# Two plain tile pairs in place of four ahead of the Strassen blocks of each feed-forward

## Chip, cores, metric

One core of a Trainium2 chip (trn2). The time is the device time of one execution in microseconds (us), the median of the runs; lower is better.

## What is computed

Two blocks of a transformer on one sequence of 1024 tokens and width 1024, in float32. The first is two layers of four kinds of attention; the second is a feed-forward, a mixer (a gated linear recurrence beside a neighbourhood attention) and another feed-forward. The change touches the two feed-forwards alone:

```python
D_FF = 2816
FFN_RES = 0.5

def _swiglu(h, w_gu, w_down):
    g, u = jnp.split(h @ w_gu, 2, axis=-1)
    return (jax.nn.silu(g) * u) @ w_down

# in second_block
x = x + FFN_RES * _swiglu(_rmsnorm(x, norm_ffn1[l]), w_ffn1_gu[l], w_ffn1_down[l])
...
x = x + FFN_RES * _swiglu(_rmsnorm(x, norm_ffn2[l]), w_ffn2_gu[l], w_ffn2_down[l])
```

## The kernel before

Everything is held transposed: the channels lie on the 128 partitions, the 1024 tokens along the columns. A product in float32 is made of three matmuls of 16-bit parts, as each operand is split into a high part (float16, clipped) and a low part (bfloat16, the rest): high by high, high by low, low by high (`product`, L1182 to L1186, so lines 1184, 1185 and 1186 are the three matmuls). Tensors by name in the profile: `residual` is XT, `operand` is XP (the split input), `arena` a large buffer with many uses, `ffn_extra` EX, `panel_raw` RAW and `panel_parts` WP (weight panels, loaded and split), `stats` STAT (its second half is ROOT), `pair` all of PSUM.

The first product of a feed-forward has 22 tile pairs: for each f, 128 channels of g and 128 of u. It comes in two forms.

**Plain pairs** (f < PLAIN_F, four before the change). Four tiles in turn j (g and u of two f), each of 2 halves of the tokens by 8 tiles of the depth by 3 matmuls = 48 matmuls of 128x512. GpSimd splits each panel (`panel`, L966 and L967). VectorE's `plain_pair` (L2572) multiplies g by ROOT, waits for ScalarE's Silu (`plain_silu`, L1923), multiplies by u, by ROOT, and splits the result. The rms sum of squares (`plain`, L1204, four float32 matmuls) stands on TensorE between the third and the fourth tile; VectorE's `variance` (L2182) frees the bank for the fourth, ScalarE's `inverse_root` (L1743) and VectorE's `refine` make ROOT of it.

**Strassen blocks** (the other f, 18 before). One f is a 2x2 by 2x2 product: g and u by the two halves of the depth, by the two halves of the tokens. `block` (L1510) makes 7 products in Winograd's form, each of 4 tiles of the depth by 3 matmuls = 12, in place of 8. Three of the seven token operands are quarters of the plain input in XP (B11, B21, B22); four are sums, made in place in the quarters Q11, Q12, Q21, Q22 of XT by `term_sum` (L2562) and split into T1, T3, T2 and T4:
- T1 of Q11 and T3 of Q12: ScalarE copies the high part (`term_part`, L1945), VectorE clips it and makes the rest (`term_split`, L2588, signals `term_ready`).
- T2 of Q22 and T4 of Q21: ScalarE copies, VectorE clips (`term_clip`), GpSimd makes the rest (`term_rest`, L1070, L1073, signals `term_ready_pool`). T4 takes the place of a quarter of XP (B12), so its copy waits for the last plain tile.

The weights of a block need four sums (`weight_sum` on VectorE, L2593) and seven splits: ScalarE copies the high part (`weight_part`, L1928), GpSimd clips it and makes the rest (`weight_rest`, L1062, lines 1066 and 1068). Both parts of the raw weights come by one DMA of 1 MB (L882), one block into EX, the next into RAW; the sums of all blocks share one buffer, so the first sum of a block waits until GpSimd has six of the seven weights of the block before. VectorE evicts a block in nine steps (`evict`, L2607), of which 6 to 8 and the split (`keep_block`) are issued ahead of the next block's first step; ScalarE keeps the first product (`first_copy`, L1949, into S1C) and makes the Silu of the two halves (`gate_silu`).

TensorE waits in block 0, besides for the weights, for T2 (product 1), T1 (product 2), T3 (product 3) and T4 (product 6), and in every block for eviction step 0 at product 3, for the first copy at product 4, for steps 1 and 2 at product 5 (products are counted from 0). The next block takes the other half of PSUM.

All queues run in the order in which they are written out, with no planner. GpSimd: panels of the plain tiles; T2's rest; the seven weights of block 0; T4's rest; then the weights of the other blocks. ScalarE before: root, Silu of pair 0, weight 0 of block 0, copies T1, T3, T2, Silu of pair 1, weights 1 to 4, Silus of pairs 2 and 3, weights 5 and 6, T4, then for each block the first copy, five weights of the next, a Silu, two weights, a Silu. VectorE before: the sums of Q11 and Q12, variance, refinement, pair 0, the sums of Q22 and Q21, pair 1, four weight sums of block 0, clip of T2, split of T1, pair 2, split of T3, pair 3, clip of T4, then the blocks: step 0, the four weight sums of the next block, steps 1 to 5. SP: the panels of all plain turns, then the raw weights of block 0 (once seven squares are added, as they lie in the same buffer), block 1, and so on; then the panels of the second product.

In block 0 the first copy waited for both of GpSimd's rests, T2 and T4 (`act.wait_ge(term_ready_pool, 2 * idx)`), as did the weights from the tenth on.

Of the kernel before, what the change touches and what calls it, by code (L numbers as in the profile page):

```python
# [28 lines left out]
ALU = mybir.AluOpType  # L29
# [19 lines left out]
PLAIN_F = 4  # L49
# [336 lines left out]
def build(nc, io):  # L386
    ctx = ExitStack()
    with ctx:
# [99 lines left out]
        S1C = [XT[:, 3584 + HALF * n:3584 + HALF * (n + 1)] for n in range(2)]  # L488
        U2, U3, FACT = XT[:, 4608:5120], XT[:, 5120:5632], XT[:, 5632:6656]
        SILH = [XT[:, 6656:7168], XT[:, 7168:7680]]  # L490
# [1226 lines left out]
        def _(act):  # L1717
# [198 lines left out]
            def ffn(idx):  # L1916
# [11 lines left out]
                def weight_part(b, i):  # L1928
# [6 lines left out]
                    if q >= NSLOTS:  # L1935
                        act.wait_ge(product_done, 7 * block_of(idx, 0) + q - NSLOTS + 1)
                    elif 5 <= q < 9:
                        j = 2 if panel_slot(f"gu{idx}", 2) == (q - 5) // 2 else 3
                        act.wait_ge(tile_ready[j], tiles_before(f"gu{idx}", PLAIN_F // 2, j))
                    elif q >= 9:  # L1940
                        act.wait_ge(term_ready, 2 * idx)
                        act.wait_ge(term_ready_pool, 2 * idx)
# [6 lines left out]
                def first_copy(b):  # L1949
                    n = block_of(idx, b)  # L1950
                    act.wait_ge(product_done, 7 * n + 1)
                    if b == 0:
                        act.wait_ge(term_ready, 2 * idx)
                        act.wait_ge(term_ready_pool, 2 * idx)
# [9 lines left out]
                weight_part(0, 0)  # L1964
# [3 lines left out]
                for i in range(1, 5):  # L1968
                    weight_part(0, i)
# [174 lines left out]
        def _(dve):  # L2144
# [415 lines left out]
            def ffn(idx):  # L2560
# [6 lines left out]
                term_sum(Q12, Q22, Q12, 10, 9)  # L2567
# [39 lines left out]
                def evict(b, step):  # L2607
# [4 lines left out]
                    if step == 0:  # L2612
                        dve.wait_ge(first_kept, g + 1)
                        dve.wait_ge(product_done, 7 * g + 2)
                        m = tt(U2, b2, s1, ALU.add)
# [18 lines left out]
                    elif step == 7:  # L2634
                        dve.wait_ge(evicted, n + 7)
                        dve.wait_ge(half_silu, 2 * g + 1)
                        m = tt(FACT[:, 0:HALF], b2, SILH[0], ALU.mult)
                    else:
                        dve.wait_ge(half_silu, 2 * g + 2)
                        m = tt(FACT[:, HALF:T], b4, SILH[1], ALU.mult)  # L2640
                    m.then_inc(evicted, 1)

                def keep_block(b):
# [3 lines left out]
                    chained(tt(FACT, FACT, ROOT, ALU.mult))  # L2647
                    t = slice((PLAIN_F + b) * T, (PLAIN_F + b + 1) * T)
                    split(AP_[0][:, t], AP_[1][:, t], FACT, act_split)

                plain_pair(0)
                term_sum(Q22, Q22, Q11, 11, 10)
# [6 lines left out]
                plain_pair(2)  # L2659
                term_split(B_T3, Q12, 2)  # L2660
                plain_pair(3)
# [451 lines left out]
```

## Time and profile before

| | us |
|---|---|
| median of 3 runs (3359.84 to 3367.77) | 3361.15 |
| the profiled execution | 3359.11 |
| its span | 3356.9 |
| TensorE matmul busy (x18771) | 3228.9 |
| VectorE busy (x2813) | 1800.6 |
| GpSimd busy (x1352) | 1807.8 |
| ScalarE busy (x2104) | 1130.8 |

The profiled execution's own time is 2.2 us above its span and 2.0 us below the median. The first feed-forward begins near 1130 us of the span, with its Strassen blocks from 1222.8 to near 1567; those of the second run from 2782.5 to near 3126. A row of the timeline gives the start, the length, the engine, the line, and in brackets how long the engine stood idle before it and what released it. Matmuls overlap, so that their length says little and the distance of their starts much.

### The profile page before, as it was taken

The numbers are of one execution on the slowest core, as the hardware profiler recorded it, in microseconds if no ns is written. First come the engines' busy times: TensorE is split into PE (matmuls) and PEld (weight loads), VectorE is DVE, ScalarE is ACT, GpSimd is POOL, SyncE is SP. The second block draws the span as 40 slices with busy tenths as digits, with TensorE's granted clock in tenths as the row PEclk, the third lists the DMA queues.
The fourth block names the chain that finished last, engine by engine and source line by source line (L and its number), as shares of the span: only waits on it lengthen the run. The fifth ranks groups of instructions, "written<-read, shape, count | busy, mean of one in ns | idle before, by whom it ended". The sixth has DMA issues, their size and how long they took to land.

```text
span 3356.9 us, 47704 instructions
## 1 busy us (share of the span) xinstructions
PE 3228.9 (96%) x18771; PEld 1658.1 (49%) x19068; DVE 1800.6 (54%) x2813; ACT 1130.8 (34%) x2104; POOL 1807.8 (54%) x1352
## 2 busy tenths in 40 slices
PE   8999998999999789999999999999999998999999
PEld 4555653655565334444445545555555443444444
DVE  4365558136546867664112476666675687766200
ACT  1434422233341523332002455555554342333000
POOL 4555752445665267775333465555565538777332
PEclk9999999999999989999999999999999999999999
DMA  3112112113021211112222111111112121111312
GB/s 132 40 51 64 55 61 92 50 40 76 27 88 45 82 44 63 54 60 97 68 69 90 34 53 53 56 53 47 35 53 95 45 104 44 63 60 42 108 51 79
DMA packets 59275, 211.70 MB, mean 63 GB/s; under 512 B 7344, under 2 KB 7728, under 8 KB 58544
## 3 DMA queue, kind: packets, MB, share of 16 engines
q1 hardware_dynamic: 54304, 191.34, 17.5%
q10 hardware_dynamic: 4752, 17.30, 1.3%
q8 instruction: 154, 2.52, 0.3%
q14 instruction: 65, 0.53, 0.1%
HBM read 181.36 MB, written 20.97 MB: 60 GB/s over the span
## 4 chain that ended last, share of the span: by engine, by line
PE 90%; DVE 5%; issue 2%; ACT 2%; POOL 1%; DMA 0%; DVEq 0%; SPq 0%; ACTq 0%; POOLq 0%
PE pair L1186 26%; PE pair L1184 26%; PE pair L1185 23%; PE pair L1404 3%; PE pair L1373 3%; PE pair L1385 2%; DVE arena L2158 2%; PE pair L1622 1%; PE pair L1648 1%; PE pair L1633 1%; PE pair L1576 1%; DVE residual L2158 1%; DVE stats L2158 1%; PE pair L1204 1%; PE pair L1362 0%
## 5 line engine op out<-in xcount | busy, mean ns | idle before, releaser
L1184 PE MATMUL pair<-operand,panel_parts 128*128 128x512 f16 x1808 | 690.7, 382 | 45.0 <-DVE operand L2158 27.6
L966 POOL TENSOR_SCALAR panel_parts<-panel_raw 128x1024 f16<-128x1024 f32 (+3 forms) x204 | 209.3, 1026 | 927.2 <-issue 657.1
L1186 PE MATMUL pair<-operand,panel_parts 128*128 128x512 f16 x1808 | 688.1, 381 | 8.4
L1185 PE MATMUL pair<-operand,panel_parts 128*128 128x512 bf16 x1648 | 627.8, 381 | 0.0
L1184 PE MATMUL pair<-arena,panel_parts 128*128 128x512 f16 (+1 forms) x1248 | 470.9, 377 | 8.7 <-issue 4.4
L967 POOL TENSOR_TENSOR panel_parts<-panel_raw,panel_parts 128x1024 bf16<-128x1024 f32 (+3 forms) x204 | 469.4, 2301 | 17.0
L1186 PE MATMUL pair<-arena,panel_parts 128*128 128x512 f16 (+1 forms) x1248 | 470.1, 377 | 4.6
L1003 POOL TENSOR_SCALAR arena<-arena,row_inv 128x256 f32<-128x256 f32 (+7 forms) x256 | 343.6, 1354 | 236.3 <-DVE row_inv L2224 235.9
L1185 PE MATMUL pair<-arena,panel_parts 128*128 128x512 bf16 (+2 forms) x1160 | 436.6, 376 | 0.0
L1184 PEld LDWEIGHTS pair<-operand,panel_parts 128*128 128x128 f16 x1808 | 177.3, 98 | 278.7 <-issue 93.9
L2161 DVE SCALAR_TENSOR_TENSOR residual<-pair,residual 128x1024 f32<-128x1024 f32 (+1 forms) x64 | 61.2, 957 | 420.1 <-PE pair L1186 392.1
L1186 PEld LDWEIGHTS pair<-operand,panel_parts 128*128 128x128 bf16 x1808 | 177.5, 98 | 215.8 <-issue 4.1
L1139 POOL TENSOR_SCALAR arena<-arena,row_inv 128x384 f32<-128x384 f32 (+1 forms) x128 | 188.5, 1483 | 161.0 <-DVE row_inv L2822 161.0
L1185 PEld LDWEIGHTS pair<-operand,panel_parts 128*128 128x128 f16 x1808 | 177.7, 98 | 176.9 <-issue 7.7
L1835 ACT ACTIVATE arena<-arena,neg_max 128x256 f32<-128x256 f32 (+7 forms) x256 | 155.8, 610 | 324.0 <-DVE neg_max L2205 323.6
L2205 DVE CUSTOM_DVE_ANT_0 arena<-pair,arena 128x256 f32<-128x256 f32 (+7 forms) x256 | 133.8, 559 | 146.6 <-PE pair L1373 79.8
L2158 DVE TENSOR_TENSOR arena<-arena 128x1024 f32<-128x1024 f32 (+3 forms) x143 | 199.3, 1394 | 22.3 <-ACT arena L2065 10.6
L1184 PEld LDWEIGHTS pair<-arena,panel_parts 128*128 128x128 f16 x1248 | 122.0, 98 | 164.6 <-issue 29.7
L1186 PEld LDWEIGHTS pair<-arena,panel_parts 128*128 128x128 bf16 x1248 | 122.2, 98 | 144.2 <-issue 0.6
L1185 PEld LDWEIGHTS pair<-arena,panel_parts 128*128 128x128 f16 x1248 | 122.2, 98 | 132.2 <-issue 3.4
L2158 DVE TENSOR_TENSOR residual<-pair,residual 128x512 f32<-128x512 f32 (+1 forms) x168 | 116.5, 711 | 89.4 <-PE pair L1186 78.2
L1737 ACT ACTIVATE arena<-pair 128x512 f32<-128x512 f32 (+2 forms) x210 | 99.4, 503 | 158.5 <-PE pair L1186 130.0
(300 smaller groups left out, 5949.8 us busy)
## 6 DMA issues: line engine op xcount, KB each, us to landing
panel_raw<-in_wl SPq DMA_DIRECT2D x58, 512.0 KB, 3.6
panel_raw<-in_wm SPq DMA_DIRECT2D x56, 512.0 KB, 3.5
ffn_extra<-in_wgu SPq DMA_DIRECT2D x18, 1024.0 KB, 5.0
panel_raw<-in_wgu SPq DMA_DIRECT2D x18, 1024.0 KB, 5.1
panel_raw<-in_wdn SPq DMA_DIRECT2D x32, 512.0 KB, 3.5
residual<-residual_spill SPq DMA_DIRECT2D x31, 512.0 KB, 7.0
residual_spill<-residual ACTq DMA_DIRECT2D x24, 512.0 KB, 2.6
panel_raw<-in_wgu SPq DMA_DIRECT2D x16, 512.0 KB, 3.6
```

What stands on the lines that cost most here:

```text
L966: chained(nc.gpsimd.tensor_scalar(hi[:, c], RAW[:, s, c], HI_MAX, -HI_MAX, ALU.min, ALU.max))
L967: nc.gpsimd.tensor_tensor(lo[:, c], RAW[:, s, c], hi[:, c], ALU.subtract).then_inc(panel_split[s], 1)
L1003: nc.gpsimd.tensor_scalar(p, p, RI[:, b:b + 1], None, ALU.mult).then_inc(slot_scaled, 1)
L1139: nc.gpsimd.tensor_scalar(p, p, RI[:, b:b + 1], None, ALU.mult).then_inc(mix_scaled, 1)
L1184: nc.tensor.matmul(out, stat[0], mov[0], start=first, stop=False, skip_group_check=skip)
L1185: nc.tensor.matmul(out, stat[0], mov[1], start=False, stop=False, skip_group_check=skip)
L1186: return nc.tensor.matmul(out, stat[1], mov[0], start=False, stop=last, skip_group_check=skip)
L1373: m = nc.tensor.matmul(out[:, c:c + w], q_of(s, u), k_of(s, u)[:, c:c + w], start=True, stop=True)
L1404: m = nc.tensor.matmul(OUTL[u.h * HD:(u.h + 1) * HD, (i // 2) * P:(i // 2 + 1) * P], v_of(s, u, kt), PTL[g][:, c0:c0 + P], start=j == 0, s ...
L1835: nc.scalar.activation(p, p, ACT.Exp, bias=NM[:, b:b + 1], scale=-1.0, accum_out=RS[:, b:b + 1]).then_inc(slot_probs, 1)
L2158: return V_.tensor_tensor(out, a, b, op)
L2205: m = V_.tensor_tensor_reduce(out=probs_of(n, s, u), in0=score_cols(s, u), in1=bias_of(s, u), scale=-1.0, scalar=3e38, op0=ALU.add, op1=AL ...
```

## The change

PLAIN_F goes from 4 to 2: one turn of four plain tiles in each feed-forward, and 20 Strassen blocks. Some buffers of the blocks lie elsewhere in XT: SILH, FACT and U3 now in quarters Q21 and Q22 (S1C and U2 stay where they were), so that the first copy and the weights from the tenth on wait for `term_ready` alone, and eviction step 0 of block 0 for T2's rest. On ScalarE weight 0 moves behind the Silu of pair 1. On VectorE the sum of Q12 moves from ahead of the variance to behind pair 0; pairs 2 and 3 are gone. FACT is now two strips, so its operations take a view with one more dimension.

```diff
-PLAIN_F = 4
+PLAIN_F = 2
...
-        S1C = [XT[:, 3584 + HALF * n:3584 + HALF * (n + 1)] for n in range(2)]
-        U2, U3, FACT = XT[:, 4608:5120], XT[:, 5120:5632], XT[:, 5632:6656]
-        SILH = [XT[:, 6656:7168], XT[:, 7168:7680]]
+        S1C = [X4[:, 3, HALF:T], X4[:, 4, 0:HALF]]
+        U2, U3, SILH = X4[:, 4, HALF:T], X4[:, 5, HALF:T], [X4[:, 6, HALF:T], X4[:, 7, HALF:T]]
+        FACT = X4[:, 5:7, 0:HALF]
...
                     elif q >= 9:
                         act.wait_ge(term_ready, 2 * idx)
-                        act.wait_ge(term_ready_pool, 2 * idx)
                     copy(WSLOT[q % NSLOTS][0], weight_source(b, i)).then_inc(weight_hi, 1)
...
                     if b == 0:
                         act.wait_ge(term_ready, 2 * idx)
-                        act.wait_ge(term_ready_pool, 2 * idx)
...
                 plain_silu(0)
-                weight_part(0, 0)
                 for home, q, n in ((B_T1, Q11, 9), (B_T3, Q12, 10), (B_T2, Q22, 11)):
                     term_part(home, q, n)
                 plain_silu(1)
-                for i in range(1, 5):
+                for i in range(5):
                     weight_part(0, i)
...
                 term_sum(Q11, Q12, Q11, 9, 8)
-                term_sum(Q12, Q22, Q12, 10, 9)
                 variance(SILP[0], f"rms{idx}", 0, 3, D, 1e-6)
...
                         dve.wait_ge(product_done, 7 * g + 2)
+                        if b == 0:
+                            dve.wait_ge(term_ready_pool, 2 * (idx - 1) + 1)
                         m = tt(U2, b2, s1, ALU.add)
...
-                        m = tt(FACT[:, 0:HALF], b2, SILH[0], ALU.mult)
+                        m = tt(FACT[:, 0], b2, SILH[0], ALU.mult)
...
-                        m = tt(FACT[:, HALF:T], b4, SILH[1], ALU.mult)
+                        m = tt(FACT[:, 1], b4, SILH[1], ALU.mult)
...
-                    chained(tt(FACT, FACT, ROOT, ALU.mult))
+                    chained(tt(FACT, FACT, ROOT.rearrange("p (a c) -> p a c", a=2), ALU.mult))
                     t = slice((PLAIN_F + b) * T, (PLAIN_F + b + 1) * T)
-                    split(AP_[0][:, t], AP_[1][:, t], FACT, act_split)
+                    hi, lo = (v[:, t].rearrange("p (a c) -> p a c", a=2) for v in AP_)
+                    split(hi, lo, FACT, act_split)
 
                 plain_pair(0)
+                term_sum(Q12, Q22, Q12, 10, 9)
                 term_sum(Q22, Q22, Q11, 11, 10)
...
                 term_split(B_T1, Q11, 1)
-                plain_pair(2)
+                if PLAIN_F > 2:
+                    plain_pair(2)
                 term_split(B_T3, Q12, 2)
-                plain_pair(3)
+                if PLAIN_F > 2:
+                    plain_pair(3)
                 term_clip(B_T4, 4).then_inc(term_clipped, 1)
```

## Rows read from the trace of the kernel before

**Rows 1.** The page: the chain that ended last, share of the span by engine.

```profile
PE 90%; DVE 5%; issue 2%; ACT 2%; POOL 1%; DMA 0%; DVEq 0%; SPq 0%; ACTq 0%; POOLq 0%
```

**Rows 2.** Stretches: us, busy (instructions) of PE, PEld, DVE, ACT, POOL; granted clock, DMA.

```profile
1181.30:1222.70 41.40, 41.24 (x191) 18.81 (x192) 29.63 (x19) 10.22 (x10) 24.02 (x13) 1.00 0.18 64
...
1278.10:1568.00 289.90, 288.53 (x1319) 131.43 (x1344) 195.70 (x252) 87.06 (x155) 211.01 (x215) 1.00 0.17 58
...
1230.60:1234.00 3.40, 0.14 (x1) 0.00 (x0) 2.21 (x3) 2.08 (x4) 1.59 (x2) 1.00 0.00 0
1234.00:1245.90 11.90, 0.00 (x0) 0.00 (x0) 6.92 (x7) 2.93 (x4) 8.65 (x6) 0.51 0.25 88
1245.90:1251.20 5.30, 5.26 (x13) 1.95 (x14) 3.74 (x4) 2.19 (x4) 3.83 (x4) 0.50 0.01 2
...
2803.80:2807.60 3.80, 3.75 (x9) 1.35 (x10) 3.73 (x4) 1.27 (x3) 2.42 (x3) 0.50 0.00 0
```

**Rows 3.** Timeline of TensorE: rms sum, fourth tile, product 3, block 1, both feed-forwards.

```profile
1166.23 1.88 PE L1204 MATMUL pair<-stats,ones 128*128 128x512 f32 x4
1170.99 0.39 PE L1184 MATMUL pair<-operand,panel_parts 128*128 128x512 f16 x1 [2.89 <-DVE arena L2182]
...
1245.94 0.59 PE L1184 MATMUL pair<-arena,ffn_extra 128*128 128x512 f16 x1 [15.20 <-DVE residual L2158]
...
1258.90 0.38 PE L1184 MATMUL pair<-operand,panel_parts 128*128 128x512 f16 x1
...
2727.38 1.88 PE L1204 MATMUL pair<-stats,ones 128*128 128x512 f32 x4
...
2803.85 0.59 PE L1184 MATMUL pair<-arena,ffn_extra 128*128 128x512 f16 x1 [13.41 <-DVE residual L2158]
...
2816.10 0.38 PE L1184 MATMUL pair<-operand,panel_parts 128*128 128x512 f16 x1
```

**Rows 4.** Timeline of VectorE in the first feed-forward.

```profile
1169.72 1.21 DVE L2182 TENSOR_SCALAR arena<-pair 128x1024 f32<-128x1024 f32 x1
...
1178.36 1.23 DVE L2158 TENSOR_TENSOR arena<-pair,arena 128x1024 f32<-128x1024 f32 x1 [1.19 <-ACT arena L1926]
...
1182.75 7.26 DVE L2158 TENSOR_TENSOR residual<-residual 128x2048 f32<-128x2048 f32 x2
...
1201.41 1.23 DVE L2158 TENSOR_TENSOR arena<-pair,arena 128x1024 f32<-128x1024 f32 x1 [10.27 <-ACT arena L1926]
...
1208.26 0.68 DVE L2158 TENSOR_TENSOR arena<-ffn_extra 128x512 f32<-128x512 f32 x1
...
1212.24 6.04 DVE L2158 TENSOR_TENSOR arena<-residual,arena 128x2048 bf16<-128x2048 f32 x1
...
1239.54 0.68 DVE L2586 TENSOR_SCALAR operand<-operand 128x2048 f16<-128x2048 f16 x1
```

**Rows 5.** The chain that ended last, in order of time: the sum of Q11.

```profile
1164.47 2.30 DVE residual L2158
```

**Rows 6.** Timeline of ScalarE: weight 0 and the first copy of block 0.

```profile
1193.98 0.63 ACT L1737 ACTIVATE ffn_extra<-ffn_extra 128x512 f16<-128x512 f32 x1 [15.72 <-DMA ffn_extra<-in_wgu]
...
1244.47 0.60 ACT L1737 ACTIVATE residual<-pair 128x512 f32<-128x512 f32 x1 [8.65 <-POOL operand L1073]
```

**Rows 7.** The page: DMA issues, count, KB each, median us to landing.

```profile
ffn_extra<-in_wgu SPq DMA_DIRECT2D x18, 1024.0 KB, 5.0
```

**Rows 8.** Timeline of GpSimd: T2's rest, weight 0, T4's rest, block 1's first weight.

```profile
1211.68 4.45 POOL L1073 TENSOR_TENSOR arena<-residual,arena 128x2048 bf16<-128x2048 f32 x1 [5.15 <-DVE arena L2586]
1216.10 2.65 POOL L1066 TENSOR_SCALAR ffn_extra<-ffn_extra 128x512 f16<-128x512 f16 x1
1218.84 1.15 POOL L1068 TENSOR_TENSOR ffn_extra<-ffn_extra 128x512 bf16<-128x512 f32 x1
...
1240.30 4.05 POOL L1073 TENSOR_TENSOR operand<-residual,operand 128x2048 bf16<-128x2048 f32 x1 [1.76 <-DVE operand L2586]
1245.67 0.61 POOL L1066 TENSOR_SCALAR panel_parts<-panel_parts 128x512 f16<-128x512 f16 x1 [1.32 <-ACT panel_parts L1737]
```

## The prediction

> **What bounds the kernel now.** I read the chain that ended last first: TensorE has 90% of it, VectorE 5% [rows 1]. That is a mean over stages, so the stretches around the first feed-forward come next [rows 2]. Two things are to be seen there. In the plain tiles TensorE takes 192 matmuls in 41.40 us, and in sixteen later Strassen blocks 1344 in 289.90 us, both 0.2157 us each with hardly a gap: those stages are TensorE's. A matmul's "busy" of 0.38 us is pipeline depth; only starts count. A plain pair has 96 matmuls (20.7 us), a block 84 (18.12 us). But between them TensorE stands: the order of its starts [rows 3] shows 15.20 us idle inside block 0 of the first feed-forward and 13.41 us in the second, after which the granted clock is 0.50 (1.2 GHz) for 5.3 and 3.8 us [rows 2]; it was 1.00 at the start of the idle time and 0.51 in the rest of it. So block 0 must be read from what it waits for. Its operands are made by a chain VectorE, ScalarE, GpSimd [rows 4 to 8], and whoever shortens the plain part must ask whether that chain still fits behind it.
>
> **The plain sum.** The cut removes four tiles per feed-forward (41.4 us) and adds two blocks (36.2 us): 5.2 us less each, 10.4 us in all, as long as TensorE never waits longer. Beside TensorE the two blocks cost nothing: in a stretch of sixteen, VectorE is busy 195.7/16 = 12.2 us and GpSimd 13.2 us per 18.1 us [rows 2]. Bytes loaded are the same. VectorE loses two plain pairs, GpSimd and SP four panels.
>
> **The new start, first feed-forward.** Times are from the span's start.
> - Q12's sum leaves the front. The rms sum starts at 1166.23 and takes 1.88 us [rows 3]; the variance behind it takes 1.21 us and ends at 1169.4 where it ended at 1170.9 [rows 4], since VectorE no longer comes to it late. The fourth plain tile starts 1.5 us sooner, and TensorE is out of plain work at 1169.4 + 10.4 = 1179.8. In the second feed-forward the rms sum itself ended at 2729.26 [rows 3], so this gives 0.2 us only.
> - VectorE from there: refinement and pair 0, 11.8 us (1170.93 to 1182.75 [rows 4]); three term sums, now all behind pair 0, at 2.30 us alone [rows 5], 6.9 us. Two took 7.26 us before because a GpSimd panel ran beside them; that panel is gone. Pair 1: one product, 1.2 us for the Silu, four operations to the split's end (1178.36 to 1182.75), 6.8 us. The 10.27 us that VectorE waited for that Silu [rows 4] go: ScalarE sat in front of it on a weight copy whose load came late [rows 6]. SP now comes to the load without the four panels ahead of it, at 1164.5, when the squares are added; 1 MB lands in 5.0 us [rows 7], the copy is wanted at 1190: I cost it at nothing, and the load would have to take 20 us more to show. Block 1's load, behind it on SP, has as much time. Four weight sums (0.69 each) 2.8, the clip of T2 (0.68) 0.7. Together, with a signal's 0.1, 29.1 us: GpSimd can start T2's rest at 1198.5.
> - GpSimd does T2's rest before any weight of block 0: 4.45 us, then clip 2.65 and rest 1.15 of the first weight [rows 8], 8.4 us with gaps. Product 0 can start at W = **1206.9**. TensorE idles 27.1 us. In the second feed-forward W = 2730.5 + 37.5 = 2768.0.
> - Product 0 runs at half clock (+2.2 us, the mean of half of 5.3 and of 3.8), products 1 to 4 follow; product 3 no longer waits for T4, as the first copy may now write before T4's rest is through. TensorE is ready for product 5 at W + 15.5.
> - Product 5 needs eviction steps 1 and 2. VectorE issues them behind the four weight sums of block 1, and these wait for GpSimd's sixth weight of block 0, since both blocks' sums share one buffer. Weight 1 takes 4.6 us beside T3's split (0.61 and 1.15, behind a rest of 2.2 and a clip of 0.6), weights 2 to 5 take 1.82 each (0.61 + 1.15 and gaps): W + 11.9. The first two sums then alternate with the seventh weight until W + 14.9; GpSimd goes on to T4's rest, 4.05 us [rows 8], and the third sum is behind it. Two sums and two eviction steps later it is W + 22.2. So a **new wait of 6.7 us** stands before product 5. In the old wait the row that starts 3.4 us into it is at half clock [rows 2], so I count a second slow start, another 2.2 us; its bounds are 0 and 2.7 us (half of 5.3).
> - Block 0 ends at W + 22.2 + 2.2 + 5.2 = W + 29.6.
>
> **Why I let T4's rest block the sums.** Trace: T1's rest on VectorE lasts 6.04 us from 1212.24 [rows 4] beside T2's rest on GpSimd, which ends at 1216.13 [rows 8]; what is left behind that is 2.15 us, its length alone. GpSimd's clip just behind it took 2.65 us where one alone takes 0.61. They take turns; they don't share. No row has a short sum behind a 4 us operation, so its bounds are 0 us and 4.05 us; I take the upper, as T1's rest is the nearest row. The Trainium skill, "SBUF — State Buffer", Who interferes with whom, says the same in general: a VectorE operation with two SBUF inputs and a GpSimd one that reads SBUF exclude each other for the whole instruction, whoever issues first. That rule speaks against this change, by some 13 us over both feed-forwards; were the ports merely shared in proportion, the sum would be the rival's below.
>
> **Sum.** Before, block 0 ended at 1258.90 and 2816.10 [rows 3]. After, two more blocks (36.2 us) follow its end: 1206.9 + 29.6 + 36.2 - 1258.9 = +13.8 us, and 2768.0 + 29.6 + 36.2 - 2816.1 = +17.7 us (the second saves less since its Silu wait was shorter). Together +31.5 us. The profiled execution took 3359.11 us and would take 3390.6; the median of the runs is 2.0 us above it, 3361.15, so I give **3393 us**, slower.
>
> **What hides what.** ScalarE's T4 copy, the weight copies and the first copy's new wait lie in TensorE's idle 27 us. The added wait of eviction step 0 for T2's rest costs nothing: T2's rest precedes weight 0 on GpSimd. ScalarE waited 8.65 us for T4's rest before its first copy [rows 6]; that goes, and what is late next is weight 0, then product 5. The new buffer homes change no size.
>
> **Rivals.**
> 1. *Turns are kinder* (0.23): GpSimd's T4 rest comes behind the four sums, or shares. Sums end at W + 16.4, product 5 starts at W + 17.8, the clock holds, block 0 ends at W + 23.0: +7.2 and +11.1, 18.3 us, 3379. For it: nothing shows the case itself. With GpSimd's 8.4 us before W at their lengths alone (4.05 + 0.61 + 1.15), 2.5 us less each, 13 us remain, 3374; only its lower end comes within 0.3%.
> 2. *The preparation is hidden* (0.07): faster. The stalls go (15.2 + 2.6 and 13.4 + 1.9 us), the starts gain 1.5 and 0.2, the matmuls 10.4: 45.2 us, 3316. It needs weight 0 when the plain tiles end, at 1179.8. It decides at 1193.1 (2750.3 in the second): with weight 0 ready sooner than that, the change wins; without the wait before product 5, at 1199.7. Against it: VectorE alone is busy until 1195, in steps that each wait for the last, and not one of them can start before the rms sum ends.
> 3. *GpSimd's lost lead* (0.10): it had block 1's weights begun 13 us ahead of that block (1245.7 [rows 8] against 1258.9), and would now have them 8 us ahead. If VectorE's sums of blocks 1 and 2 are late too, 3 to 6 us more in each feed-forward: 3402. Against: 5 us of GpSimd's 18 are free in each block.
> That the change does something other than it says I give nothing: the constant alone sets 20 blocks.
>
> **Numbers.** My forecast has 0.60. Measurement can tell this kernel's change from none at about 0.3%, 10 us. Faster by more 0.07 (rival 2); within 0.08 (the low end of rival 1 and a front that is 5 us shorter than I count); slower by more 0.85. The range runs from rival 1 with part of its low end, 3372, to rival 3, 3402; rival 2 is left out.
>
> **What would show it.** Right: TensorE idle near 27 us before block 0's first product in both feed-forwards, then 6 to 7 us before product 5, put down to VectorE; no wait of 13 to 15 us before product 3; the third weight sum of block 1 at over 4 us; the fourth plain tile 1.5 us earlier in the first feed-forward; a block still 18.1 us. Wrong: product 5 following product 4 at once (rival 1), a first wait under 14 us (rival 2), or a gap in each later block (rival 3).

## The result and the profile after

The changed kernel takes **3391.65 us**, median of 4 runs (3389.5 to 3393.58), beside 3360.51 us for the kernel before on the same chip: ratio 1.0088, 95% interval 1.007 to 1.0105. It is slower by some 30 us, 0.9%; 3393 us was forecast. The profiled execution took 3390.85 us, its span is 3389.1.

The chain that ended last, share of the span by engine; it answers to [rows 1]:

```profile
PE 92%; DVE 4%; POOL 2%; ACT 1%; issue 1%; DMA 0%; DVEq 0%; ACTq 0%; POOLq 0%
```

TensorE's share has risen while the kernel got slower, and the share tells nothing of why. GpSimd's went from 1% to 2%, a hint of where to look. The stretches (us, then busy time and instructions of PE, PEld, DVE, ACT and POOL, then the granted clock and the DMA share) answer to [rows 2]:

```profile
1180.30:1207.80 27.50, 0.23 (x2) 0.00 (x0) 25.61 (x19) 10.43 (x11) 8.54 (x4) 0.58 0.00 0
1207.80:1213.00 5.20, 5.15 (x15) 1.98 (x16) 3.16 (x2) 0.34 (x1) 5.03 (x4) 0.60 0.00 0
1213.00:1222.90 9.90, 9.90 (x47) 4.30 (x44) 4.18 (x4) 1.71 (x4) 9.57 (x10) 1.00 0.08 7
1222.90:1228.80 5.90, 0.09 (x1) 0.00 (x0) 5.87 (x5) 1.36 (x3) 5.82 (x4) 0.73 0.41 167
1228.80:1235.80 7.00, 6.91 (x24) 2.78 (x25) 1.93 (x3) 2.30 (x4) 6.67 (x9) 0.74 0.01 2
1290.00:1580.00 290.00, 289.16 (x1330) 128.81 (x1329) 211.81 (x250) 85.31 (x153) 204.33 (x218) 1.00 0.17 56
```

TensorE is empty for 27.5 us while VectorE works nearly all of it, and again for 5.9 us while VectorE and GpSimd both are full. Behind them come stretches with a granted clock of 0.60 and 0.74. The long stretch of blocks is as before, at a granted clock of 1.00. TensorE's timeline (start, us, engine, line, operation, names, shapes, count, idle time before and what ended it) answers to [rows 3]:

```profile
1166.80 1.88 PE L1204 MATMUL pair<-stats,ones 128*128 128x512 f32 x4
1170.00 0.39 PE L1184 MATMUL pair<-operand,panel_parts 128*128 128x512 f16 x1 [1.32 <-DVE arena L2179]
...
1207.85 0.61 PE L1184 MATMUL pair<-operand,ffn_extra 128*128 128x512 f16 x1 [27.32 <-POOL ffn_extra L1068]
...
1228.89 0.58 PE L1184 MATMUL pair<-operand,panel_parts 128*128 128x512 f16 x1 [5.91 <-DVE pair L2155]
...
1235.81 0.38 PE L1184 MATMUL pair<-operand,panel_parts 128*128 128x512 f16 x1
...
2742.55 1.88 PE L1204 MATMUL pair<-stats,ones 128*128 128x512 f32 x4
...
2783.25 0.60 PE L1184 MATMUL pair<-operand,ffn_extra 128*128 128x512 f16 x1 [26.97 <-POOL ffn_extra L1068]
...
2804.29 0.58 PE L1184 MATMUL pair<-operand,panel_parts 128*128 128x512 f16 x1 [5.13 <-DVE pair L2155]
...
2811.97 0.38 PE L1184 MATMUL pair<-operand,panel_parts 128*128 128x512 f16 x1
```

The first product of block 0 waits for GpSimd, product 5 for VectorE, block 1 starts at 1235.81 and 2811.97. VectorE's timeline answers to [rows 4]: the three term sums, the clip of T2 (two instructions in one row, the second is T1's), T1's rest, and the four weight sums of block 1:

```profile
1181.76 6.94 DVE L2155 TENSOR_TENSOR residual<-residual 128x2048 f32<-128x2048 f32 x3
...
1198.41 1.29 DVE L2582 TENSOR_SCALAR arena<-arena 128x2048 f16<-128x2048 f16 x2
1199.73 6.03 DVE L2155 TENSOR_TENSOR arena<-residual,arena 128x2048 bf16<-128x2048 f32 x1
...
1219.35 1.02 DVE L2155 TENSOR_TENSOR arena<-panel_raw 128x512 f32<-128x512 f32 x1 [3.35 <-POOL panel_parts L1068]
1220.40 1.53 DVE L2155 TENSOR_TENSOR arena<-arena,panel_raw 128x512 f32<-128x512 f32 x1
1221.96 4.43 DVE L2155 TENSOR_TENSOR panel_raw<-panel_raw 128x512 f32<-128x512 f32 x1
1226.32 1.09 DVE L2155 TENSOR_TENSOR arena<-panel_raw,arena 128x512 f32<-128x512 f32 x1
```

GpSimd's timeline in the same stretch answers to [rows 8]: T2's rest and weight 0, and T4's rest.

```profile
1199.18 4.44 POOL L1073 TENSOR_TENSOR arena<-residual,arena 128x2048 bf16<-128x2048 f32 x1 [37.77 <-DVE arena L2582]
1203.59 2.65 POOL L1066 TENSOR_SCALAR ffn_extra<-ffn_extra 128x512 f16<-128x512 f16 x1
1206.33 1.47 POOL L1068 TENSOR_TENSOR ffn_extra<-ffn_extra 128x512 bf16<-128x512 f32 x1
...
1221.34 4.50 POOL L1073 TENSOR_TENSOR operand<-residual,operand 128x2048 bf16<-128x2048 f32 x1
```

The two timelines side by side show the point: a sum that takes 0.69 us alone (the experiment const shows it so) starts 0.62 us into T4's rest, takes 4.43 us, and ends 0.55 us behind it.

**Where the time went.** The rms sum is the last thing ahead of the start that both kernels do alike. From it to block 1's first product the kernel before took 1258.90 - 1166.23 = 92.67 us and 2816.10 - 2727.38 = 88.72 us [rows 3], the changed one 69.01 and 69.42, and then it has two blocks more (36.26 us): +12.60 and +16.96 us. The rest of 32.2 us between the spans: 0.57 us lay ahead of the first rms sum already, 2.0 between block 1 of the first feed-forward and the second rms sum, 0.1 behind block 1 of the second.

### The profile page after: what moved, and what is told of

The parts are those of the page before. It is cut to its first block, busy times and chain, and to the rows that moved or that the text cites. A ratio compares the mean times of both kernels' runs of the same rounds, so it can differ in the third digit from the quotient of the medians.

```text
span 3389.1 us, 48055 instructions
## 1 busy us (share of the span) xinstructions
PE 3241.2 (96%) x19020; PEld 1651.3 (49%) x19020; DVE 1841.4 (54%) x2857; ACT 1149.3 (34%) x2140; POOL 1814.3 (54%) x1392
## 4 chain that ended last, share of the span: by engine, by line
PE 92%; DVE 4%; POOL 2%; ACT 1%; issue 1%; DMA 0%; DVEq 0%; ACTq 0%; POOLq 0%
PE pair L1184 26%; PE pair L1185 25%; PE pair L1186 25%; PE pair L1404 3%; PE pair L1373 3%; PE pair L1385 2%; PE pair L1622 1%; PE pair L1648 1%; DVE arena L2155 1%; PE pair L1633 1%; PE pair L1576 1%; DVE residual L2155 1%; PE pair L1204 1%; PE pair L1362 0%; POOL ffn_extra L1066 0%
## 5 line engine op out<-in xcount | busy, mean ns | idle before, releaser
L1184 PE MATMUL pair<-operand,panel_parts 128*128 128x512 f16 x1696 | 650.8, 384 | 53.3 <-DVE operand L2155 26.9
L966 POOL TENSOR_SCALAR panel_parts<-panel_raw 128x1024 f16<-128x1024 f32 (+3 forms) x196 | 197.9, 1010 | 869.9 <-issue 612.3
L1185 PE MATMUL pair<-operand,panel_parts 128*128 128x512 bf16 x1696 | 648.6, 382 | 0.0
L1186 PE MATMUL pair<-operand,panel_parts 128*128 128x512 f16 x1696 | 648.1, 382 | 0.0
L1184 PE MATMUL pair<-arena,panel_parts 128*128 128x512 f16 (+1 forms) x1264 | 476.7, 377 | 8.9 <-issue 4.4
L1185 PE MATMUL pair<-arena,panel_parts 128*128 128x512 bf16 (+1 forms) x1264 | 475.9, 376 | 0.0
L1186 PE MATMUL pair<-arena,panel_parts 128*128 128x512 f16 (+1 forms) x1264 | 475.9, 376 | 0.0
L967 POOL TENSOR_TENSOR panel_parts<-panel_raw,panel_parts 128x1024 bf16<-128x1024 f32 (+3 forms) x196 | 446.9, 2280 | 16.3
L1184 PEld LDWEIGHTS pair<-operand,panel_parts 128*128 128x128 f16 x1696 | 166.6, 98 | 275.2 <-issue 96.0
L1186 PEld LDWEIGHTS pair<-operand,panel_parts 128*128 128x128 bf16 x1696 | 166.7, 98 | 204.2 <-issue 6.6
L1185 PEld LDWEIGHTS pair<-operand,panel_parts 128*128 128x128 f16 x1696 | 166.9, 98 | 165.4 <-issue 10.3
L2155 DVE TENSOR_TENSOR arena<-arena 128x1024 f32<-128x1024 f32 (+3 forms) x139 | 189.0, 1359 | 22.2 <-ACT arena L2062 10.5
L2155 DVE TENSOR_TENSOR residual<-pair,residual 128x512 f32<-128x512 f32 (+1 forms) x184 | 127.2, 709 | 74.4 <-PE pair L1186 63.4
L2155 DVE TENSOR_TENSOR pair<-pair,residual 128x512 f32<-128x512 f32 x120 | 84.0, 700 | 129.0 <-PE pair L1186 127.6
```

The lines of the kernel that those rows point to most:

```text
L966: chained(nc.gpsimd.tensor_scalar(hi[:, c], RAW[:, s, c], HI_MAX, -HI_MAX, ALU.min, ALU.max))
L967: nc.gpsimd.tensor_tensor(lo[:, c], RAW[:, s, c], hi[:, c], ALU.subtract).then_inc(panel_split[s], 1)
L1184: nc.tensor.matmul(out, stat[0], mov[0], start=first, stop=False, skip_group_check=skip)
L1185: nc.tensor.matmul(out, stat[0], mov[1], start=False, stop=False, skip_group_check=skip)
L1186: return nc.tensor.matmul(out, stat[1], mov[0], start=False, stop=last, skip_group_check=skip)
L2155: return V_.tensor_tensor(out, a, b, op)
```

## Experiments

Whole times differ from run to run by about as much as some of the parts that are looked for: the first rms sum starts anywhere from 1162.24 to 1168.82 us in these profiles, though nothing ahead of it was edited. So beside each ratio (to the kernel before, on the same chip) this table has the length from the rms sum's start to block 1's first product in both feed-forwards, and the length of block 1. Among the kernels with two pairs only clipown's interval lies clear of the changed kernel's, among those with four only f4both's of f4's; what sets the others apart from these two is read from the lengths, which are from one profile of each kernel.

```
kernel     pairs  median us  ratio (95% interval)      to block 1    block 1
before       4    3360.5     1                         92.67  88.72  18.13 18.13
f4           4    3340.36    0.9951 (0.9934-0.9968)    80.54  79.10  18.13 18.13
f4own        4    3342.47    0.9946 (0.9929-0.9962)    78.99  79.30  18.13 18.13
f4pieces     4    3336.59    0.9933 (0.992-0.9947)     75.27  75.04  20.58 22.26
f4steps      4    3336.21    0.9931 (0.9917-0.9944)    73.81  73.61  21.26 22.95
f4both       4    3330.63    0.9911 (0.9895-0.9928)    73.83  73.83  18.74 18.74
after        2    3391.65    1.0088 (1.007-1.0105)     69.01  69.42  18.13 18.13
const        2    3390.76    1.0094 (1.0077-1.0111)    70.67  70.13  18.13 18.13
own          2    3382.42    1.0072 (1.0055-1.0089)    62.48  62.14  18.96 18.97
pieces       2    3389.12    1.0094 (1.0077-1.0111)    67.84  66.25  18.41 19.09
clip         2    3381.14    1.0059 (1.0042-1.0076)    64.40  63.73  18.47 18.13
clipown      2    3377.22    1.0047 (1.003-1.0064)     59.02  59.24  19.32 19.09
wfirst       2    3390.24    1.0089 (1.0072-1.0106)    68.17  69.00  18.46 18.13
need         2    3381.31    1.0063 (1.0049-1.0077)    61.84  62.52  18.53 18.37
```

With two pairs, 36.26 us have to be added to "to block 1" before it is held against a row with four.

### The two halves of the change: f4 and const

f4, from the changed kernel:

```diff
-PLAIN_F = 2
+PLAIN_F = 4
```

> The changed kernel with four plain pairs again (twenty of Strassen's): the new homes, the new order of ScalarE and the added waits stay. My theory (the cost lies in the plain work that is gone as cover, and the homes and order are a help by themselves): the wait before the first product of Strassen's, 27.3 and 27.0 us in the changed kernel, falls to under 4 us; the one of 15 us before product 3 of the kernel before does not come back; product 5 still waits some 5 us; about 9 us less per feed-forward than the kernel before, some 3342 us, so a time below both kernels. Rival (the homes and the order cost time by themselves, GpSimd's weights losing their lead over the blocks): at or over the kernel before, 3360 to 3370 us. Rival (they do nothing): 3360 us, with the waits of the kernel before.

Measured: 3340.36 us. (With four plain pairs there are 18 Strassen blocks, not the twenty that the expectation names.) In place of 15.20 us TensorE waits 0.53 us before product 3, and 3.65 us before product 5, in the second feed-forward too. TensorE's timeline of f4, product 5 and block 1:

```profile
1234.69 0.58 PE L1184 MATMUL pair<-operand,panel_parts 128*128 128x512 f16 x1 [3.65 <-DVE pair L2155]
...
1242.78 0.38 PE L1184 MATMUL pair<-operand,panel_parts 128*128 128x512 f16 x1
```

Block 1 starts 12.13 and 9.62 us sooner after the rms sum than before. Product 0 follows the plain tiles with no wait. The homes (where the buffers lie, and with them what the first copy waits for) and the order of the queues pay by themselves, 17 us by the medians, and both rivals fall. Which of the two pays was not taken apart.

const, from the kernel before, with guards on the pairs that are gone:

```diff
-PLAIN_F = 4
+PLAIN_F = 2
```

> The kernel before with two plain pairs in place of four and nothing else of the change: old homes, old order. My theory: the first product of Strassen's waits some 26 us as in the changed kernel, since the same chain (variance, root, halves, T2's rest) ends it; product 3 waits some 9 us more, where the changed kernel waited 5.9 and 5.1 before product 5; 3385 to 3395 us, near the changed kernel. Rival (the new homes and order are worth nothing, or cost): under 3385 us. Rival (they are worth what they are worth with four pairs, 18 us): over 3400 us.

Measured: 3390.76 us, level with the changed kernel. Its TensorE timeline:

```profile
1208.39 0.61 PE L1184 MATMUL pair<-operand,ffn_extra 128*128 128x512 f16 x1 [23.30 <-POOL ffn_extra L1068]
...
1227.20 0.59 PE L1184 MATMUL pair<-arena,ffn_extra 128*128 128x512 f16 x1 [8.07 <-DVE residual L2158]
```

The first wait is 2.7 us shorter than the 26 that I expected (24.64 us in the second feed-forward), product 3's is 8.07 and 9.21, and product 5 does not wait. So the same homes and order are worth 17 us behind four pairs (21.8 by the lengths of the table) and next to nothing behind two (2.4 by the lengths, nothing by the medians). The constant costs 33 us without them and 51 us with them (3391.65 - 3340.36); the lengths give 31.9 and 51.3. What the new order gives at product 3 it takes at product 5, and Q12's sum, behind pair 0 now, lies on VectorE's chain: product 0 comes 41.05 us after the rms sum's start where it comes 39.57 us after it here. In const the four sums come when T4's rest is through, and VectorE's timeline has the third at its length alone:

```profile
1229.68 0.69 DVE L2158 TENSOR_TENSOR panel_raw<-panel_raw 128x512 f32<-128x512 f32 x1
```

### The wait before product 5: own, pieces, f4own

own, from the changed kernel: block 1's sums need no longer wait for block 0's sixth weight.

```diff
+        S_ODD = arena(7168, 3 * HALF)
...
-            v = S_EARLY if PLAIN_F + b < 9 else S_LATE
+            v = S_LATE if PLAIN_F + b >= 9 else S_ODD if b % 2 else S_EARLY
...
-                        if b > 0:
+                        if PLAIN_F + b > 9:
                             dve.wait_ge(weight_lo, 7 * (g - 1) + 6)
+                        elif b > 1:
+                            dve.wait_ge(weight_lo, 7 * (g - 2) + 6)
```

> The changed kernel, with a sum buffer of its own for every second early block, so that block 1's weight sums wait for block -1's reader and no longer for product 5 or 6 of block 0's. My theory: VectorE makes block 1's sums in its idle time ahead of or between the products, the wait of 5.9 and 5.1 us before product 5 goes or shrinks to what T4's rest leaves, with the half-speed stretch behind it; 5 to 16 us less than the changed kernel. Rival (the wait belongs to T4's rest on GpSimd and the third sum behind it, 4.43 us where it takes 0.69 alone, whoever owns the buffer): no change within 2 us.

Measured: 3382.42 us; product 5's wait is gone, and a remainder of 1.33 and 0.56 us stands before product 6, which starts at 1226.72 when T4's rest is through (1226.62). VectorE's timeline of own has the sums ahead of T4's rest (1222.55 there), the third 0.98 us long:

```profile
1215.73 1.01 DVE L2156 TENSOR_TENSOR arena<-panel_raw 128x512 f32<-128x512 f32 x1
1216.78 1.53 DVE L2156 TENSOR_TENSOR arena<-arena,panel_raw 128x512 f32<-128x512 f32 x1
1218.34 0.98 DVE L2156 TENSOR_TENSOR panel_raw<-panel_raw 128x512 f32<-128x512 f32 x1
```

Block 1 starts 6.53 and 7.28 us sooner and is itself 0.8 us longer; some 12 us in both feed-forwards, of which the medians show 9 and the ratios 5. By the lengths the theory held, and the rival, no change within 2 us, did not.

pieces, from the changed kernel: T4's rest as four instructions.

```diff
-                    nc.gpsimd.tensor_tensor(lo, q, hi, ALU.subtract).then_inc(term_ready_pool, 1)
+                    if n == 0:
+                        nc.gpsimd.tensor_tensor(lo, q, hi, ALU.subtract).then_inc(term_ready_pool, 1)
+                        return
+                    for k in range(4):
+                        m = nc.gpsimd.tensor_tensor(lo[:, k], q[:, k], hi[:, k], ALU.subtract)
+                    m.then_inc(term_ready_pool, 1)
```

> The changed kernel with T3's and T4's rest on GpSimd in four instructions each in place of one (T2's stays whole). Theory A (a short VectorE instruction that is issued behind a running GpSimd one waits until that one ends): the third weight sum, 4.43 us beside T4's rest of 4.50, falls to 2 us or less, and the wait before product 5 from 5.9 and 5.1 us to about 3; 4 to 8 us less in all. Theory B (the two engines share the port evenly and the sum is merely slowed): the sum keeps over 3 us, and the time stays within 2 us.

Measured: 3389.12 us, 2.5 us less by the medians where theory A named 4 to 8, and no less by the ratios. (The edit is T4's alone; T3's rest, which the expectation names too, is VectorE's.) VectorE's timeline of pieces:

```profile
1217.54 1.53 DVE L2160 TENSOR_TENSOR panel_raw<-panel_raw 128x512 f32<-128x512 f32 x1
```

The sum takes 1.53 us in place of 4.43 (1.53 in the second feed-forward too), beside four pieces of 5.83 us in all; product 5's wait falls from 5.91 and 5.13 to 3.52 and 3.07 us. So theory A holds for what happens on the engines, and the time hardly follows: 1.17 and 3.17 us of block 1's start are gained, and part of that is lost again in block 1. In the first feed-forward TensorE restarts at 1222.11 and reaches block 1 at 1230.21: 8.10 us for two products that took 6.92 in the changed kernel and take 5.18 at full clock, which eats half of what the wait gave.

f4own is own with four pairs.

> Four plain pairs with the homes and the order of the change (3340.36 us, span 3334.2, one wait of 3.6 us in each feed-forward) and the own sum buffer for odd early blocks (which took 9 us where two pairs are plain). My theory (the 3.6 us are block 1's weight sums, made late for want of their buffer, and a slow start comes behind them): the wait goes, 3.6 and some 1 to 2 us of slow start twice, so 7 to 11 us less, 3330 us, below both kernels. Rival (the wait is the last term's rest on GpSimd, whoever owns the buffer): within 2 us of 3340 us, the wait still there.

Measured: 3342.47 us, the same wait of 3.65 and 3.64 us. My theory was wrong here and the rival right: behind four pairs GpSimd has six of block 0's weights before VectorE comes to the sums (in f4 at 1224.40 and 1225.48 us), so their buffer holds nothing up, and the third sum lies behind T4's rest as ever. VectorE's timeline of f4own:

```profile
1229.86 4.44 DVE L2156 TENSOR_TENSOR panel_raw<-panel_raw 128x512 f32<-128x512 f32 x1
```

### The 27 us before product 0: wfirst, clip, clipown, need

wfirst, from the changed kernel, on GpSimd:

```diff
+                weight_rest(0, 0)
                 term_rest(B_T2, Q22, 0)
-                for i in range(7):
+                for i in range(1, 7):
                     weight_rest(0, i)
```

> The changed kernel with weight 0 of block 0 ahead of T2's rest on GpSimd. Product 0 needs weight 0 and no term of T2; weight 0's high part is there at 1191.4 us, so its rest ends near 1195.5. My theory (each product waits for its own operands): product 0 starts near 1196 after a wait of some 15.5 us, product 1 then waits for T2's rest and weight 1 till about 1207, so that block 0 ends 2 to 5 us sooner and the time is 4 to 10 us below the changed kernel. Rival (the block's end is set by what stands behind, GpSimd's seven weights and the sums of block 1): the wait only moves from product 0 to product 1, no change within 2 us.

Measured: 3390.24 us. TensorE's timeline of wfirst:

```profile
1192.88 0.61 PE L1185 MATMUL pair<-operand,ffn_extra 128*128 128x512 f16 x1 [12.90 <-POOL ffn_extra L1068]
...
1207.90 0.61 PE L1185 MATMUL pair<-arena,ffn_extra 128*128 128x512 f16 x1 [10.09 <-POOL ffn_extra L1068]
...
1227.13 0.58 PE L1185 MATMUL pair<-operand,panel_parts 128*128 128x512 f16 x1 [7.11 <-DVE pair L2156]
```

The wait of 27.3 us has become three. Block 1 comes 0.84 and 0.42 us sooner, where 2 to 5 were expected: the rival was right. Product 0 only stood in front of the chain that T2's rest and GpSimd's weights make.

clip, from the changed kernel, on VectorE:

```diff
+                term_clip(B_T2, 3).then_inc(term_clipped, 1)
                 plain_pair(1)
                 for n in range(4):
                     weight_sum(0, n)
-                term_clip(B_T2, 3).then_inc(term_clipped, 1)
```

> The changed kernel with the clip of T2's high half moved ahead of the second plain pair on VectorE; nothing else. My theory (GpSimd's idle 37.8 us end when VectorE comes to that clip at 1198.4 us, and the wait of 27.3 us before product 0 is what stands ahead of it in VectorE's queue): the clip can run at 1188.6, so T2's rest starts some 9 to 10 us sooner, the wait before product 0 falls from 27.3 to about 18 us, T2's rest may take up to 6 us beside VectorE's work; with T1's rest (done at 1205.7) and T3's (1209.9) the next to be waited for, some 6 to 12 us less per feed-forward, 3367 to 3379 us in all. Rival (weight 0, not T2, releases product 0, and the weights come no sooner): the wait moves by under 4 us, or what it loses returns whole before products 2 and 3, 3388 us or more.

Measured: 3381.14 us. GpSimd's timeline of clip:

```profile
1190.05 4.07 POOL L1073 TENSOR_TENSOR arena<-residual,arena 128x2048 bf16<-128x2048 f32 x1 [27.96 <-DVE arena L2582]
```

T2's rest starts 9.8 us sooner after the rms sum, and the first wait falls to 16.06 us. But block 1 comes only 4.61 and 5.69 us sooner, below the 6 to 12 that I expected. TensorE's timeline of clip tells where the rest went:

```profile
1203.05 0.39 PE L1184 MATMUL pair<-arena,ffn_extra 128*128 128x512 f16 x1 [0.91 <-POOL ffn_extra L1068]
...
1207.22 0.39 PE L1184 MATMUL pair<-arena,ffn_extra 128*128 128x512 f16 x1 [1.41 <-POOL ffn_extra L1068]
...
1211.39 0.39 PE L1184 MATMUL pair<-arena,ffn_extra 128*128 128x512 f16 x1 [1.41 <-POOL ffn_extra L1068]
...
1224.62 0.59 PE L1184 MATMUL pair<-operand,panel_parts 128*128 128x512 f16 x1 [7.87 <-DVE pair L2155]
```

Products 1, 2 and 3 now wait for GpSimd's weights, each 4.17 us behind the last (2.65 for the clip and 1.47 for the rest, beside VectorE's T1 and T3), and product 5's wait grows to 7.87 us.

clipown is both.

> The early clip and the own sum buffer together, two pairs plain. My theory (two places, so the two gains add or nearly): clip's gain and 9 us more, 3358 to 3372 us; the wait that is left, some 18 us before product 0 and a few before products 2 and 3, is still above what the two pairs of plain work save (10.4 us), so at or above the kernel before. Rival (the two shorten the same stretch and only the larger counts): no better than the early clip alone.

Measured: 3377.22 us; against the changed kernel block 1 comes 9.99 and 10.18 us sooner in place of 4.61 and 5.69 with clip alone and 6.53 and 7.28 with own alone: the two add for the greater part, as they lie in two places, and the time misses the forecast (3358 to 3372 us). Product 5 no longer waits; product 6 waits 2.73 us for T4's rest in both feed-forwards.

need puts everything in the order of the products; beside own's buffer and the pieces, on GpSimd wfirst's edit, and on ScalarE and VectorE:

```diff
                 plain_silu(0)
-                for home, q, n in ((B_T1, Q11, 9), (B_T3, Q12, 10), (B_T2, Q22, 11)):
-                    term_part(home, q, n)
+                term_part(B_T1, Q11, 9)
+                weight_part(0, 0)
+                term_part(B_T3, Q12, 10)
+                term_part(B_T2, Q22, 11)
+                for i in range(1, 7):
+                    weight_part(0, i)
                 plain_silu(1)
...
                 term_sum(Q22, Q22, Q11, 11, 10)
-                term_sum(Q21, Q21, Q22, 12, 11)
-                plain_pair(1)
                 for n in range(4):
                     weight_sum(0, n)
                 term_clip(B_T2, 3).then_inc(term_clipped, 1)
                 term_split(B_T1, Q11, 1)
                 term_split(B_T3, Q12, 2)
+                term_sum(Q21, Q21, Q22, 12, 11)
...
+                tt(AFP[1], g[:, :], ROOT, ALU.mult).then_inc(tile_taken[2], 1)
...
+                tt(AFP[1], u[:, :], SILP[1], ALU.mult).then_inc(tile_taken[3], 1)
                 term_clip(B_T4, 4).then_inc(term_clipped, 1)
+                evict(0, 0)
...
+                chained(tt(AFP[1], AFP[1], ROOT, ALU.mult))
+                split(AP_[0][:, T:2 * T], AP_[1][:, T:2 * T], AFP[1], act_split)
```

> Two plain pairs, everything of the preparation in the order in which the products need it: block 0's weight sums and T2's clip ahead of the second plain pair, T1, T3, the last term's sum, then the pair, with its second half behind the eviction's step 0; on ScalarE weight 0 behind T1's high half and all seven weights ahead of the second Silu; on GpSimd weight 0 first; own sum buffer; T4's rest in four pieces. My theory (the cost of two pairs is VectorE's and GpSimd's chain that four pairs cover, and an order can shorten it but not hide it): block 0 ends 18 to 24 us sooner than in the changed kernel (27.3 + 5.9 us of waits become some 12 to 16), 3343 to 3358 us; so better than the kernel before, but not than four pairs with the new order. Rival (GpSimd's weights, slowed beside VectorE, are the bound whatever the order): no better than 3370 us.

Measured: 3381.31 us; my theory's 3343 to 3358 was far off, the rival's bound (no better than 3370) held, and block 1 comes 7.17 and 6.90 us sooner, not 18 to 24. Waits of 23.6 us are left in block 0 of the first feed-forward, where I expected 12 to 16. TensorE's timeline of need:

```profile
1199.32 0.61 PE L1191 MATMUL pair<-arena,ffn_extra 128*128 128x512 f16 x1 [14.79 <-POOL ffn_extra L1069]
...
1221.80 0.59 PE L1191 MATMUL pair<-operand,panel_parts 128*128 128x512 f16 x1 [4.79 <-DVE pair L2160]
```

Product 1 waits for weight 1, which comes behind T2's rest on GpSimd (from 1190.65, 8.4 us sooner after the rms sum than in the changed kernel) and takes 4.2 us beside T1's rest. Product 5 still waits for steps 1 and 2, which stand behind the rest of the second pair and the four sums. Nothing that four pairs cover was made shorter, only put in another order. Whether some other order of two pairs does better stays open, and steps 1 and 2 ahead of the sums were not tried with two; with 36.26 us added, clipown's 59.02 us is 95.28, against 73.83 of the best with four.

### Four pairs without the wait: f4pieces, f4steps, f4both

f4pieces is the edit of pieces with four pairs.

> Four plain pairs with the homes and the order of the change (ratio to the kernel before 0.9951, one wait of 3.6 us before product 5 in each feed-forward, which an own sum buffer left in place), and T4's rest on GpSimd in four instructions in place of one. My theory (the third weight sum on VectorE, 4.44 us for 0.69, waits for the end of the GpSimd instruction that runs beside it): that sum falls to about 1.5 us, the wait before product 5 goes, 6 to 8 us less, ratio 0.993. Rival (the wait then falls to the weight sums as a whole): wait over 2 us left, ratio within 0.001 of 0.9951.

Measured: 3336.59 us, ratio 0.9933. The third sum falls from 4.44 to 1.53 us, as my theory had it. The wait before product 5 of block 0 falls to 1.29 us, block 1's start gains 5.27 and 4.06 us, but block 1 is 2.45 and 4.13 us longer: its own product 5 waits 2.29 us. By these lengths 2.7 us are left of the 6 to 8 that I expected.

f4steps, from f4, for block 0 only:

```diff
+                    if b == 0:
+                        evict(0, 1)
+                        evict(0, 2)
                     if more:
                         for n in range(4):
                             weight_sum(b + 1, n)
-                    evict(b, 1)
-                    evict(b, 2)
+                    if b > 0:
+                        evict(b, 1)
+                        evict(b, 2)
```

> Four plain pairs with the homes and the order of the change, T4's rest in one piece, but in block 0 VectorE's steps 1 and 2 of the eviction, for which product 5 waits, ahead of block 1's four weight sums. My theory (the wait of 3.6 us is those steps' place in VectorE's queue behind the sums): the wait before product 5 goes; the sums come some 5 us later, and block 1's second product may wait a little for them; 0 to 8 us less, ratio 0.993 to 0.9951. Rival (the sums are then late for block 1 and their wait takes its place in full): ratio 0.995 or more, with a wait of 3 us or more at the start of block 1.

Measured: 3336.21 us, ratio 0.9931; block 1's start gains 6.73 and 5.49 us, block 1 is 3.1 and 4.8 us longer. TensorE's timeline of f4steps, product 5 of block 1:

```profile
1256.20 0.38 PE L1184 MATMUL pair<-operand,residual 128*128 128x512 f16 x1 [2.37 <-DVE pair L2155]
```

Part of each theory: the first wait is queueing and goes, another of 2.4 us comes one block later. Neither of the two kernels can be told from f4 by its interval.

f4both joins own's buffer and the steps first in blocks 0 and 1 (`if b < 2`).

> Four plain pairs with the homes and the order of the change, the own sum buffer for odd early blocks, and the eviction's steps 1 and 2 ahead of the next block's weight sums in blocks 0 and 1. With the steps first in block 0 alone (ratio 0.9931), the first wait before product 5 was gone, but block 1's product 5 waited 2.4 us in each feed-forward, since its steps stood behind block 2's sums and these behind GpSimd's weights of block 1. My theory (that wait is the same queueing one block later): it goes too, 2.4 us and 1 to 3 us of slow start in each feed-forward, 5 to 10 us less, ratio 0.990 to 0.992. Rival (GpSimd's and VectorE's work of the first blocks is late by an amount that has to be waited out somewhere): the wait moves on to block 2 or to block 1's first products, ratio 0.993 or more.

Measured: **3330.63 us**, ratio 0.9911 (0.9895 to 0.9928), the fastest of all. Of its profile, the waits on TensorE from 1150 to 1290 us (engine, line, what was waited for: total, times, longest):

```profile
PE pair L1185 <- DVE arena L2180: 1.3, 1, 1.3
PE pair L1185 <- DVE residual L2156: 1.0, 2, 0.5
PE pair L1185 <- DVE pair L2156: 0.5, 1, 0.5
PE pair L1185 <- DVE operand L2156: 0.5, 1, 0.5
```

Nothing over 1.3 us is left. The wait that f4steps had in block 1 is gone, and block 1 takes 18.74 us in place of 21.26 and 22.95: it was the same queueing one block later. How much of that is the buffer's and how much the steps' was not taken apart.

## Why the prediction was right, and where its sizes were off

- **The plain sum and the front.** The fourth tile comes 3.20 us after the rms sum's start where it came 4.76 before: 1.56 us sooner, 1.5 forecast (in the second feed-forward 0.11, 0.2 forecast). Blocks still take 18.13 us, with no gap in the later ones, so rival 3 is out.
- **W.** Forecast 40.67 and 40.62 us after the rms sum's start, measured 41.05 and 40.70. The chain of VectorE up to T2's clip and of GpSimd up to weight 0 is read off right; 0.3 us of the difference is weight 0's rest, 1.47 us where 1.15 was taken from [rows 8]. wfirst and clip show that this wait is no single one: wfirst cuts it into parts and gains 1.3 us in both starts together, clip gains 10.3 of the 54.3 us. That the preparation needs its cover, which [rows 2] suggested, is what f4 against the changed kernel shows: product 0 follows the plain tiles with no wait, and 51 us are gone.
- **No wait before product 3.** Right; f4 has 0.53 us where 15.20 stood, and const, with the old homes and order, still waits 8.07 us there. That ScalarE's copies and the load of block 0 cost nothing is right too: weight 0's copy follows the Silu at once at 1190.82, the first copy waits for product 0 alone.
- **The wait before product 5.** The mechanism is right: third sum 4.43 us, and pieces brings it to 1.53, const to 0.69. The size was 6.7 us, measured 5.91 and 5.13. The step that was mis-sized is when T4's rest starts: W + 14.9 forecast, W + 13.5 measured (1221.34), since the sixth weight was through sooner and the first two sums and the seventh weight took 2.0 us in place of 3.0. The rest itself took 4.50 us and not 4.05. So product 5 started at W + 21.0 in both feed-forwards, not W + 22.2. The rule cited from the Trainium skill, "SBUF — State Buffer", Who interferes with whom, agrees with these rows as far as they go: a sum of 0.69 us took 4.43 beside a rest of 4.50 and ended behind it. Rival 1 is out.
- **The slow starts.** 2.2 us each were forecast. Product 0 to the wait before product 5 took 15.13 and 15.91 us, 15.5 forecast (five products of 2.59 us and 2.2 are 15.15, so the forecast wait of 6.7 us should have been 7.05; the end of block 0 does not hang on it); products 5 and 6 took 6.92 and 7.68, 7.4 forecast. Block 0 ends at W + 27.96 and W + 28.72, not W + 29.6.
- **The sum.** +12.60 and +16.96 us, together 29.6, where 31.5 was forecast. Of the whole time's 32.2 us between the profiles, 2.6 lie outside both starts; that the forecast of 3393 comes so near owes something to that.
- **Hidden preparation** (rival 2): out; product 0 started 14 and 18 us behind the points that were named.

What the prediction did not see: it took the change as one, and the half with the homes and the order was by itself a gain of 17 us behind four pairs.

## What to carry to other kernels

A stage that looks like the bound may be the cover for the preparation of the next: before shortening it, follow the chain of the next stage's first operands and find the moment from which it shows. Test a change of two parts by each part alone, since one may pay and be hidden under the other, and what it is worth alone can be nothing in the other's company. A wait behind a queue is best mended in the queue (what the next product needs goes first), and then looked for again one block later; moving the released instruction forward alone only cuts the wait into parts.

## What the runs showed of the hardware

- A short VectorE operation issued during a GpSimd one was held to its end: 4.43, 4.44 and 4.44 us for 0.69 us (the changed kernel, f4, f4own); against GpSimd pieces of about 1.5 us it took 1.53.
- The slow start behind a wait did not follow the wait's length. Products 5 and 6 take 5.18 us at the full 2.4 GHz; they took 6.92 and 7.68 us behind waits of 5.91 and 5.13 us (the changed kernel), 8.09 and 6.86 behind 3.65 both times (f4), 6.54 and 6.86 behind 3.65 and 3.64 (f4own), 8.10 and 6.87 behind 3.52 and 3.07 (pieces), and 7.26 and 6.59 behind 7.87 both times (clip). In these profiles a wait of 3 to 8 us cost 1.4 to 2.9 us more than itself, and with the wait cut by two fifths (pieces) that went from 1.7 to 2.9 us in one feed-forward and from 2.5 to 1.7 in the other.
